# DeltaNet: the first level's T made by GpSimd from the masked matrix, and one set of key products for both directions of the first pair

## The edit

The 16 matmuls per pair that turned U into T (`turn_u`), and the two copies of T out of the bank that followed, are gone. GpSimd instead multiplies M with the level's mask (two operations of 128x256, into `D_VT`) and adds the identity (four operations of 64x256, into `D_T`). It does so after the masked copies of the first level and before those of the second. VectorE's first write of `D_VT` now waits for that T. In the first pair of each layer the key-key and query-key products are made for one direction, and both directions read that bank.

```diff
--- before.py
+++ after.py
@@ -135,7 +135,7 @@
            at_s=12, at_m=12, at_e=24, at_t=12, at_pt=12, at_pv=12, at_n=24, at_o=3,
            b_mm=3, b_v=3, b_t=3, b_ev=3,
            d_x=9, d_d0=6, d_e=12, d_pool=6, d_m=6, d_mt=3, d_t1=3, d_ct=30, d_w=15, d_we=30,
-           d_tt=15, d_uu=15, d_u=30, d_t=30, d_uvk=6, d_uve=3, d_uwe=6, d_kd=6,
+           d_tt=12, d_uu=15, d_u=30, d_t=30, d_uvk=6, d_uve=3, d_uwe=6, d_kd=6,
            s_ws=12, s_vn=6, s_z=6, s_st=6, s_o=6, s_or=6,
            oc_sq=2, oc_v=4, oc_mm=3, oc_ev=3, gsig=4,
            br_mm=24, br_ev=8, wo_mm=1, o_up=20, o_lo=20,
@@ -144,6 +144,7 @@
 
 
 TILE = ((0, 0), (1, 2), (2, 1))
+KEYS_OF = [(0, 1) if a != b else (0,) for a, b in TILE]
 
 TCOL = (0, LAT0, LAT0 + P)
 
@@ -1112,6 +1113,17 @@
                                 wait(pool, "d_w", layer, 5 * pair + s - 1)
                             nc.gpsimd.tensor_tensor(D_C[d], D_M[d], lm[:, s, d].unsqueeze(1).to_broadcast([P, DNH, CHUNK]),
                                                     ALU.mult).then_inc(S["d_ct"], 1)
+                        if s == 1:
+                            for d in range(2):
+                                link(nc.gpsimd.tensor_tensor(D_VT[d], D_M[d], lm[:, 0, d].unsqueeze(1).to_broadcast([P, DNH, CHUNK]), ALU.mult))
+                            for x in range(2):
+                                for d in range(2):
+                                    grown = nc.gpsimd.tensor_tensor(D_T[x][CH[d]], D_VT[d][CH[x]],
+                                                                    eyeP[CH[x]].unsqueeze(1).to_broadcast([CHUNK, DNH, CHUNK]), ALU.add)
+                                    if d == 0:
+                                        link(grown)
+                                grown.then_inc(S["d_t"], 1)
+                                wait(pool, "d_t", layer, 2 * LAST * pair + x + 1)
                     wait(pool, "d_uu", layer, 5 * pair + LAST)
                     for d in range(2):
                         t = TILE[pair][d]
@@ -1522,13 +1534,6 @@
                                 last = mm(lane_bank(4, d)[r, h], D_M[d][r, h], eyeP[r], start=True, stop=True)
                     return last
 
-                def turn_u():
-
-                    for h in range(DNH):
-                        for c, d in QUADS:
-                            last = mm(lane_bank(3, c)[CH[d], h], D_U[d][CH[c], h], eyeP[CH[c]], start=True, stop=True)
-                    return last
-
                 def by_mask(odd):
 
                     for h in range(DNH):
@@ -1567,7 +1572,7 @@
                                       inclU if d == 0 else inclL, start=True, stop=True)
                         last.then_inc(S["d_x"], 1)
                     for half, j0 in ((0, 4), (1, 0)):
-                        for d in range(2):
+                        for d in KEYS_OF[pair]:
                             for h in range(DNH):
                                 for c in range(2):
                                     c0 = TCOL[TILE[pair][d]] + CHUNK * c
@@ -1588,8 +1593,6 @@
                         else:
                             wait(pe, "d_u", layer, 2 * LAST * pair + 2 * (s - 1))
                         by_mask(odd).then_inc(S["d_w"], 1)
-                        if s == 1:
-                            turn_u().then_inc(S["d_tt"], 1)
                         fill(pair, f"w{s}")
                         wait(pe, "d_we", layer, 2 * LAST * pair + 2 * s)
                         wait(pe, "d_t", layer, 2 * LAST * pair + 2 * s)
@@ -2318,14 +2321,12 @@
                         go(D_QEG[d], v3(B[2 + 3 * d][:, :], 4), ACT.Exp).then_inc(S["d_e"], 1)
                     gates_of(pair, "in")
                     gates_of(pair, "turn")
-                    wait(act, "d_tt", layer, LAST * pair + 1)
-                    copy(D_T[0], lane_bank(3, 0)).then_inc(S["d_t"], 1)
                     for s in range(1, LAST + 1):
                         gates_of(pair, f"w{s}")
                         wait(act, "d_uu", layer, LAST * pair + s)
                         copy(D_U[0], lane_bank(4, 0)).then_inc(S["d_u"], 1)
                         if s < LAST:
-                            wait(act, "d_tt", layer, LAST * pair + s + 1)
+                            wait(act, "d_tt", layer, (LAST - 1) * pair + s)
                             copy(D_T[0], lane_bank(3, 0)).then_inc(S["d_t"], 1)
                         gates_of(pair, f"u{s}")
                     wait(act, "d_uvk", layer, 2 * pair + 2)
@@ -2889,10 +2890,10 @@
                     wait(dve, "d_x", layer, 3 * pair + 3)
                     for x in range(2):
                         wait(dve, "d_e", layer, 4 * pair + x + 1)
-                        v.tensor_tensor(D_QK[x], lane_bank(3, x, 1), D_QK[x], ALU.mult)
+                        v.tensor_tensor(D_QK[x], lane_bank(3, KEYS_OF[pair][x % len(KEYS_OF[pair])], 1), D_QK[x], ALU.mult)
                     for x in range(2):
                         wait(dve, "d_pool", layer, 2 * pair + x + 1)
-                        v.tensor_tensor(D_M[x], lane_bank(3, x, 0), D_M[x], ALU.mult).then_inc(S["d_m"], 1)
+                        v.tensor_tensor(D_M[x], lane_bank(3, KEYS_OF[pair][x % len(KEYS_OF[pair])], 0), D_M[x], ALU.mult).then_inc(S["d_m"], 1)
                     wait(dve, "d_m", layer, 2 * pair + 2)
                     eye = eyeP.unsqueeze(1).to_broadcast([P, DNH, CHUNK])
                     wait(dve, "d_mt", layer, pair + 1)
@@ -2905,15 +2906,14 @@
                     lower_gates(splits_by(pair, "turn"))
                     for s in range(1, LAST + 1):
                         wait(dve, "d_w", layer, LAST * pair + s)
+                        if s == 1:
+                            wait(dve, "d_t", layer, 2 * LAST * pair + 2)
                         for c in range(2):
                             v.tensor_tensor(D_VT[c], lane_bank(2, c), eye, ALU.add).then_inc(S["d_we"], 1)
-                        if s == 1:
-                            wait(dve, "d_tt", layer, LAST * pair + 1)
-                            v.tensor_copy(D_T[1], lane_bank(3, 1)).then_inc(S["d_t"], 1)
                         wait(dve, "d_uu", layer, LAST * pair + s)
                         v.tensor_copy(D_U[1], lane_bank(4, 1)).then_inc(S["d_u"], 1)
                         if s < LAST:
-                            wait(dve, "d_tt", layer, LAST * pair + s + 1)
+                            wait(dve, "d_tt", layer, (LAST - 1) * pair + s)
                             v.tensor_copy(D_T[1], lane_bank(3, 1)).then_inc(S["d_t"], 1)
                         lower_gates(splits_by(pair, f"w{s}"))
                     for step in range(2):
```

## The program it belongs to

```python
def gated_delta_chunked(q, k, v, g, beta, s0):
    ...
    incl = idx[:, None] >= idx[None, :]
    strict = idx[:, None] > idx[None, :]
    diff = gc[..., :, None] - gc[..., None, :]
    decay = jnp.where(incl, jnp.exp(jnp.where(incl, diff, 0.0)), 0.0)
    kb = kc * bc[..., None]
    m = jnp.where(strict, jnp.einsum('nbhid,nbhjd->nbhij', kb, kc) * decay, 0.0)
    eye = jnp.eye(DN_CHUNK, dtype=m.dtype)
    t_inv = lax.linalg.triangular_solve(eye + m, jnp.broadcast_to(eye, m.shape), left_side=True, lower=True,
                                        unit_diagonal=True)
    u = jnp.einsum('nbhij,nbhje->nbhie', t_inv, vc * bc[..., None])
    w = jnp.einsum('nbhij,nbhjd->nbhid', t_inv, kb * jnp.exp(gc)[..., None])
    qk = jnp.einsum('nbhid,nbhjd->nbhij', qc, kc) * decay
    ...
```

## The kernel as it stood

| | before |
|---|---|
| time, median of 3 runs | 1762.52 us (1761.04 to 1764.02) |
| profiled execution, time | 1756.35 us |
| profiled execution, span | 1754.5 us |
| TensorE busy | 1692.4 us (96%) |
| VectorE busy | 1059.6 us (60%) |
| ScalarE busy | 797.3 us (45%) |
| GpSimd busy | 263.1 us (15%) |
| chain that ended last | TensorE 81%, DMA 7%, VectorE 4%, ScalarE 4%, issue 3%, GpSimd 1% |

### One profiled run, no edit

How to read it: one execution, slowest core, us unless ns; L and a number is a source line. 1 busy time by engine, 2 the same in 40 slices (tenths; PEclk the granted TensorE clock), 3 DMA queues, 4 the chain that set the end, 5 groups by cost and what they waited for, 6 DMA issues and landing times.

```text
span 1754.5 us, 32595 instructions
## 1 busy us (share of the span) xinstructions
PE 1692.4 (96%) x14139; PEld 1436.9 (82%) x14139; DVE 1059.6 (60%) x1446; ACT 797.3 (45%) x1111; POOL 263.1 (15%) x232
## 2 busy tenths in 40 slices
PE   5999999999999999999999999999999999999997
PEld 4899788889989999987999788889978665567885
DVE  2877557558645343334966656657739644436897
ACT  3346832236344232225356732336446534336775
POOL 2620033231000000002610033240003000000011
PEclk9999999999999999999999999999999999999999
DMA  9662152215752434328542053216748999989994
GB/s 363 200 241 90 49 230 74 98 50 174 259 179 97 144 98 142 137 103 300 186 173 75 37 221 96 76 50 232 268 147 288 383 362 337 381 308 395 392 383 185
DMA packets 175256, 351.05 MB, mean 200 GB/s; under 512 B 5225, under 2 KB 60545, under 8 KB 174608
## 3 DMA queue, kind: packets, MB, share of 16 engines
q1 hardware_dynamic: 170880, 334.50, 53.1%
q0 software_dynamic: 4240, 14.56, 2.3%
HBM read 320.46 MB, written 28.58 MB: 199 GB/s over the span
## 4 chain that ended last, share of the span: by engine, by line
PE 81%; DMA 7%; DVE 4%; ACT 4%; issue 3%; POOL 1%; SPq 0%; POOLq 0%; DVEq 0%; ACTq 0%
PE bank L1262 7%; PE bank L1264 5%; PE bank L1263 5%; PE bank L1891 5%; PE bank L1742 4%; PE bank L1744 4%; PE bank L1743 3%; PE bank L1302 3%; PE bank L1860 3%; PE bank L1304 3%; PE bank L1303 3%; PE bank L1863 3%; PE bank L1861 3%; PE bank L1175 2%; DMA ring<-in_moe_w_up 2%
## 5 line engine op out<-in xcount | busy, mean ns | idle before, releaser
L2050 ACT ACTIVATE ring_split<-ring 128x1024 fp32r<-128x1024 f32 (+2 forms) x85 | 119.3, 1430 | 170.3 <-DMA ring<-in_ffn_w_up 99.1
L1264 PE MATMUL bank<-hT_hi,ring_split 128*128 128x384 f32 x576 | 194.2, 337 | 0.0
L3064 DVE TENSOR_TENSOR ring_split<-ring,ring_split 128x2048 fp32r<-128x2048 f32 (+1 forms) x27 | 71.6, 2684 | 138.6 <-ACT ring_split L2050 138.6
L1262 PE MATMUL bank<-hT_hi,ring_split 128*128 128x384 f32 x384 | 141.2, 368 | 0.0
L1304 PE MATMUL bank<-ring_split,hT_hi 128*128 128x256 f32 x480 | 135.3, 282 | 0.0
L1263 PE MATMUL bank<-hT_lo,ring_split 128*128 128x384 f32 x384 | 128.6, 335 | 0.0
L847 DVE TENSOR_TENSOR ring_split<-ring,w_upper_a 128x2048 fp32r<-128x2048 f32 (+2 forms) x54 | 96.5, 1814 | 52.3 <-PE bank L1891 32.1
L1742 PE MATMUL bank<-hT_hi,ring_split 128*128 128x384 f32 x352 | 119.8, 340 | 1.4 <-DVE hT_lo L3049 1.4
L1744 PE MATMUL bank<-hT_hi,ring_split 128*128 128x384 f32 x352 | 119.4, 339 | 0.0
L1743 PE MATMUL bank<-hT_lo,ring_split 128*128 128x384 f32 x352 | 118.0, 335 | 0.0
L842 ACT ACTIVATE w_upper_a<-ring 128x2048 fp32r<-128x2048 f32 (+2 forms) x54 | 80.5, 1529 | 62.8 <-PE bank L1863 36.4
(11 more groups left out here) (475 smaller groups left out, 4346.2 us busy)
## 6 DMA issues: line engine op xcount, KB each, us to landing
ring<-in_w_in SPq DMA_DIRECT2D x28, 2048.0 KB, 9.1
ring<-in_ada_w SPq DMA_DIRECT2D x24, 2048.0 KB, 11.4
ring<-in_moe_w_down SPq DMA_DIRECT2D x18, 1536.0 KB, 9.9
ring<-in_moe_w_gate SPq DMA_DIRECT2D x26, 1024.0 KB, 8.2
ring<-in_moe_w_up SPq DMA_DIRECT2D x26, 1024.0 KB, 10.7
ring<-in_w_branch SPq DMA_DIRECT2D x8, 1536.0 KB, 8.3
ring<-in_ffn_w_gate SPq DMA_DIRECT2D x11, 1024.0 KB, 5.2
ring<-in_ffn_w_up SPq DMA_DIRECT2D x11, 1024.0 KB, 7.8
```

Of the source, the lines that this page charges most:

```text
L1262: mm(out, hi, hT_hi[:, k], start=k == 0, stop=False)
L1264: last = mm(out, lo, hT_hi[:, k], start=False, stop=k == KT - 1)
L2050: return go(out, in_, ACT.Copy)
```

## Timing with the edit

Run time went up by 1.0%.

| | before | after |
|---|---|---|
| time, first runs | 1761.78 us median of 4 (1760.01 to 1764.02) | 1781.71 us median of 4 (1772.57 to 1784.76) |
| ratio to before, 95% interval | | 1.0102 (1.0079 to 1.0125) |
| a second batch, both kernels on one chip | 1762.18 us median of 9 | 1779.11 us median of 4 (1776.50 to 1780.78), ratio 1.0096 (1.0073 to 1.0119) |
| profiled execution, time and span | 1756.35 and 1754.5 us | 1772.57 and 1770.7 us |
| mean granted clock of TensorE | 0.996 | 0.992; 0.985 to 0.986 in the three other runs |

What follows compares the result with a forecast made beforehand. TensorE was taken to bound the kernel, busy for 96% of the span. Waits for T of 7.6 us (four pairs) and 2.2 us (first pairs), about 10 us, less small overlaps, gave 1771 us, between 1764 and 1776 us.

Steps and rivals of the forecast that it cites:

- the first mechanism: First level of each pair: GpSimd's chain completes T later, so grown_u starts later and TensorE idles.
- The sum: Six pairs: 7.6 us from four pairs plus 2.2 us from the first pairs, about 10 us slower.
- the delay of T: Second pair, first level: T complete near 303.6 us, so grown_u starts near 304.5 instead of 302.65 us.
- That TensorE would wait for GpSimd's T, with no gate units left to cover it: Before grown_u: TensorE loses 1.9 us in each of four pairs and 1.1 us in each of two first pairs.
- The price of GpSimd's pieces: GpSimd's chain for T: two products of 0.65 us, four additions of 0.6, six waits of about 0.1; 4.3 us.
- the term for VectorE working beside them: GpSimd's chain for T: a weight subtraction of VectorE falls into it and adds 0.7 us.
- TensorE has nothing to fill the difference with: Before grown_u, second pair: the later start is lost time on TensorE, 1.9 us in each of four pairs.
- Sharing the first pair's products: First pair: half of 2 us of products go, 1 us a layer, but this only lengthens the wait for T.
- The removed turning of U: First level of each pair: TensorE is freed of about 0.5 us a pair, 3 us over six pairs.

## Looking back

### Why the prediction was wrong

The prediction was 1771 us, slower by about 9 us, with 1764 to 1776 us as its range and 0.82 for slower. The time was 1781.7 us, and 1779.1 us in a second batch, where the kernel before took 1762.2: slower, but by about twice as much. The direction and the first mechanism, a T that comes too late, were right. The sum had one term somewhat too small (the delay of T), and lacked one altogether: it priced the new wait as idle time alone, without the lower clock behind it.

The main cause, in two parts. First, TensorE waits in every pair for T, because GpSimd makes it late: 16.3 us of waiting in the six pairs of the changed kernel, none before. Second, TensorE's granted clock falls from 2.4 to 1.2 GHz for a while behind these waits, and the matmuls that follow take longer. The second part was isolated by giving TensorE 11 matmuls of no use to do inside the wait: T came as late, the clock did not fall behind it, and the time was 1769.4 us instead of 1779.1 us. So the clock costs 9.7 us of the 16.9 us by the medians, and 9.1 us by the rows of the two traces; the other 7.3 us stay with the 11 matmuls in place, and go with the wait itself. The first was isolated by moving 2.5 us of other work of GpSimd behind T: with all the same work on the engine the kernel took 1767.4 us, 4.7 us over the kernel before. That takes away most of the wait and with it the low clock, so it prices both parts together.

The account for the two stretches in which the six pairs lie. It is read from the starts of TensorE's rows, in the trace of the kernel before and in that of the changed kernel's second batch (an execution of 1780.78 us); these stretches grew by 17.1 us:

| term | predicted | by the rows |
|---|---|---|
| first level, from the masked products to the growing of U, which needs T, 2.33 us before; 4.85 us (2 pairs) and 4.55 us (4 pairs) after | | +13.9 us |
| first pair's products, 0.94 us in each layer | | -1.9 us |
| sum of these two | +9.8 us | +12.0 us |
| from there to the next masked products, 1.53 us (2 pairs) and 1.52 us (4 pairs) longer at the low clock | none | +9.1 us |
| a stop of TensorE in the first pair of each layer, in this trace of the kernel before and not in this one of the changed kernel | none | -4.3 us |

The terms come to 16.8 of the 17.1 us. That this is also close to the 16.9 us between the medians is partly chance: the two profiled executions are 24 us apart, and the 7 us outside these stretches belong to no term here. The low clock comes there too, at places that change from run to run: ahead of the first pair, from 196 to 204 us, the granted clock was 0.57 and 0.58 in that trace of the changed kernel and 1.00 in that of the kernel before, which had 0.81 and 0.76 from 532 to 540 us.

Point by point:

- That TensorE would wait for GpSimd's T, with no gate units left to cover it: right. In the second pair I put T's end 5.0 us after the end of the masked copies; it was 5.4 us (300.92 to 306.31). I put TensorE's delay at 1.9 us; it was 2.2 us. In the first pairs I put it at 1.1 us; it was 2.5 us, of which the earlier arrival of TensorE pays 0.95, so 1.6 us. Together that is 2.2 us too little.
- The price of GpSimd's pieces: right where VectorE did nothing beside them. I put each addition at 0.6 us and each completion wait at 0.1 us; they took 0.63 us and 0.07 to 0.08 us, four of them 2.77 us. Half the partitions made them no shorter, as I had assumed. Too small was the term for VectorE working beside them, 0.7 us. In the second pair one addition began while a weight subtraction of VectorE (two operands in SBUF) ran, and it took 1.50 us; the next, with VectorE idle, took 0.64 us (rows of the chain that ends last, changed kernel: start us, us, what):

```profile
302.68 1.50 POOL work L1121
...
304.25 0.64 POOL work L1121
```

  The two masked products took 0.3 us more than the same product alone (0.67 us), which makes about 1.1 us in all. The subtraction took 1.69 us, against 1.21 us in the kernel before. The Trainium skill, SBUF — State Buffer, section "Who interferes with whom", says that a VectorE instruction with two SBUF inputs contends with a GpSimd instruction that reads SBUF; the trace agrees, with these two pairs of numbers (1.50 against 0.64 us, 1.69 against 1.21 us). With T made earlier the four additions took as long (3.70 against 3.63 us), so the gain there came from their place in the queue; what the contention costs by itself no run shows.
- "TensorE has nothing to fill the difference with", and I left it at that. This is the step that failed: I priced the wait as idle time alone. The wait of 2.6 us in the second pair was followed by a granted clock of 0.65 over a window of 4 us, and a stretch that takes 3.37 us at the full clock took 4.90 us; over the six pairs that is the 9.1 us that the sum lacked. The Trainium skill, TensorE: Matmul & The Clock Gate, section "Part 1: The HAM clock gate", says that TensorE's default is the throttled state and that activity releases it; the trace agrees (0.65 behind the idle wait, 1.00 where the 11 matmuls filled it), and by that rule a prediction of a new wait has to look at what the clock does behind it.
- Sharing the first pair's products: right in itself (TensorE at the turning of M 0.95 us earlier; alone, 1761.0 against 1762.7 us, which the runs can't tell from no difference), and right that behind GpSimd's T it brings nothing. With GpSimd's T alone the kernel was slower than before by a ratio of 1.0079 (1.0054 to 1.0104), with both by 1.0096 to 1.0102; the intervals overlap, so the runs do not tell these two apart. The traces do, at one place: in the first pair TensorE waits 1.8 us with T alone and 2.9 us with both, and only behind the longer wait did the clock fall, so from the shared products to the second level the first pair took 18.9 to 19.1 us with both and 17.3 us with T alone. There, saving 0.95 us of matmuls ahead of a wait cost some 1.7 us.
- The removed turning of U: right, it frees about 0.5 us a pair (in the kernel before, the first level's stretch from masked products to the growing of U, with the turning in it, takes 2.33 us and the second level's, with as many gate units and without the turning, 1.86 us); this gain is already in the first row of the table.

### What to carry to other kernels

Work moved from the bottleneck engine to an idle one has to be ready before the bottleneck engine gets there: follow the idle engine's own queue up to that point, its neighbours and completion waits too, not its busy share (15% here). Where a change makes TensorE wait for some microseconds, add the slower clock behind the wait to the price; here it was two thirds of the added delay again (9.1 us beside 13.9 us). If the wait can't be avoided, a few matmuls of no use in it, which end before it does, are cheap: 11 of them gave back 9.7 us (1769.4 us), while 20, longer than the wait, left the kernel at 1776.7 us. Ordering the helper engine's queue so that the awaited result comes first gave about as much (1767.4 us) without any added work.

### What the runs showed of the hardware that I had not expected

- Not every wait is followed by the low clock. Behind the waits of 2.6 to 2.9 us the clock fell in four of six pairs in one run of the changed kernel and in six of six in another, and with GpSimd's T alone in four of four; behind waits of 1.8 us and of up to 1.4 us it never did. It is not tied to the wait for T: it fell also behind stops of 2.4 us (with the shared products alone) and 2.0 us (with T made earlier) for which no wait is shown, and not behind such stops of 1.9 us and less.
- The changed kernel's time is uneven: 1772.57 us at a mean clock of 0.992 and 1780.37 to 1784.76 us at 0.985 to 0.986. That four and not six pairs had the low clock explains only part of it: between its two traces (1772.57 and 1780.78 us) the pairs differ by 2.7 us of the 8.2 us, and the rest lies elsewhere.
- A matmul of the 128x128 identity with itself in f32 took 0.23 us in a row of them (4.63 us for 20), in two records each.
- TensorE sometimes stops in the first pair of a layer with nothing to wait for that the profile shows. In the kernel before, one such row of its timeline is

```profile
248.34 0.27 PE L1536 MATMUL bank<-work 64*64 64x64 f32 x1 [1.89 <-issue]
```

  at a place where the DMA engines are busy throughout (a DMA share of 1.01 in the 4 us window before it). It came once in each layer of the kernel before (2.2 and 2.1 us longer than without) and in neither layer of the changed kernel's two traces, so in these traces 4.3 us come back. It is no property of the kernel before alone: such stops of 0.8 to 2.4 us came with the shared products alone and with T made earlier in both layers, and with GpSimd's T alone and with the 11 matmuls in the first layer. In the last case T was awaited as long as in the changed kernel, so the wait for T does not always hide the stop. Each time the DMA queue for instructions moved a packet within 2 us ahead of the stop (at 246.0 us here), so late code is a candidate; but the changed kernel has such a packet at the same point of its program (250.4 us) and no stop. What it is was not tried and stays open.
